# Hybrid attention encoder step: input blocks ahead of the second weight unit, value products by four heads

**Profile.** One profiled execution on the slowest core, in us unless ns is written; L12 is line 12 of the kernel. 1 busy time (PEld: TensorE's weight loads), 2 busy tenths in 40 slices (PEclk: granted clock), 3 DMA queues, 4 the chain that ended last, 5 costly groups with the idle time before them and its releaser, 6 DMA issues.

```text
span 1793.5 us, 31434 instructions
## 1 busy us (share of the span) xinstructions
PE 1756.1 (98%) x12122; PEld 1693.5 (94%) x12122; DVE 1013.3 (56%) x1526; ACT 699.0 (39%) x1368; POOL 630.0 (35%) x517
## 2 busy tenths in 40 slices
PE   7999999999999999999999999999999999999998
PEld 7999888999999999999999998789999999999997
DVE  5563445474783655747546534445658655747463
ACT  5244345313442433434431633543234333434243
POOL 1323311243134453544333232113430454544433
PEclk9999999999999999999999999999999999999999
DMA  5233513442222131221222244143321231321212
GB/s 166 91 115 128 138 70 113 143 145 81 71 77 101 54 112 52 103 83 62 79 84 71 92 130 115 62 148 128 134 71 70 80 109 49 105 83 65 100 54 89
DMA packets 65167, 171.30 MB, mean 96 GB/s; under 512 B 8216, under 2 KB 16056, under 8 KB 64888
## 3 DMA queue, kind: packets, MB, share of 16 engines
q1 hardware_dynamic: 63896, 167.73, 28.1%
q10 hardware_dynamic: 1152, 1.97, 0.3%
HBM read 151.03 MB, written 19.43 MB: 95 GB/s over the span
## 4 chain that ended last, share of the span: by engine, by line
PE 90%; DVE 4%; ACT 2%; DMA 1%; POOL 1%; issue 1%; SPq 0%; POOLq 0%; DVEq 0%; ACTq 0%
PE acc L1606 36%; PE acc L1420 12%; PE acc L1683 11%; PE psU L1683 9%; PE acc L1638 4%; PE psS L1683 3%; PE acc L1552 2%; PE psU L1371 1%; PE psU L1385 1%; PE acc L1537 1%; DMA w_raw<-in_w 1%; PE acc L1350 1%; PE psU L1400 1%; POOL w_lo L722 1%; ACT w_hi L787 1%
## 5 line engine op out<-in xcount | busy, mean ns | idle before, releaser
L722 POOL TENSOR_TENSOR w_lo<-w_raw,w_hi 128x512 fp32r<-128x512 f32 x204 | 273.7, 1362 | 638.7 <-ACT w_hi L787 638.7
L787 ACT ACTIVATE w_hi<-w_raw 128x1024 fp32r<-128x1024 f32 (+2 forms) x194 | 173.8, 897 | 426.6 <-PE acc L1606 378.8
L732 POOL TENSOR_TENSOR w_lo<-w_raw,w_hi 128x256 fp32r<-128x256 f32 (+1 forms) x160 | 132.1, 846 | 238.5 <-ACT w_hi L787 238.5
L751 POOL TENSOR_TENSOR s_raw<-w_raw 128x512 f32<-128x512 f32 x72 | 105.0, 1459 | 248.3 <-DVE s_lo L2086 109.9
L2436 DVE TENSOR_TENSOR xT<-acc,xT 128x640 f32<-128x640 f32 x88 | 72.6, 825 | 198.8 <-PE acc L1606 164.4
L807 ACT ACTIVATE s_hi<-s_raw 128x512 fp32r<-128x512 f32 x144 | 90.2, 627 | 138.8 <-POOL s_raw L751 54.0
L1420 PE MATMUL acc<-h_hi,w_hi 128*128 128x320 f32 x512 | 134.4, 344 | 2.8 <-DVE qA L2355 1.3
L2086 DVE TENSOR_TENSOR s_lo<-s_raw,s_hi 128x512 fp32r<-128x512 f32 x144 | 111.7, 790 | 41.5 <-ACT s_hi L807 41.1
L2086 DVE TENSOR_TENSOR a_lo<-w_raw,a_hi 128x512 fp32r<-128x512 f32 x108 | 119.2, 1103 | 22.6 <-ACT a_hi L807 22.1
L1606 PE MATMUL acc<-h_hi,w_hi 128*128 128x320 f32 x512 | 118.8, 313 | 2.0 <-POOL w_lo L722 2.0
L1606 PE MATMUL acc<-act_hi,w_hi 128*128 128x320 f32 x518 | 118.7, 310 | 1.0 <-POOL w_lo L732 1.0
(11 more groups left out here) (344 smaller groups left out, 4809.3 us busy)
## 6 DMA issues: line engine op xcount, KB each, us to landing
w_raw<-in_w SPq DMA_DIRECT2D x116, 512.0 KB, 3.5
w_raw<-in_w_pairs SPq DMA_DIRECT2D x72, 512.0 KB, 3.4
w_raw<-in_w SPq DMA_DIRECT2D x48, 256.0 KB, 2.5
gates<-gate SPq DMA_DIRECT2D x32, 320.0 KB, 2.2
tmp<-gates SPq DMA_DIRECT2D x32, 320.0 KB, 3.3
w_raw<-in_w SPq DMA_DIRECT2D x32, 320.0 KB, 2.7
cb_t<-in_cb_t SPq DMA_DIRECT2D x16, 256.0 KB, 3.0
cb_v<-in_cb_v SPq DMA_DIRECT2D x16, 256.0 KB, 2.7
```

The costliest lines, as they stand in the source:

```text
L722: ins = pool.tensor_tensor(w_lo[:, s, a:b], w_raw[:, s, a:b], w_hi[:, s, a:b], ALU.subtract)
L732: ins = pool.tensor_tensor(w_lo[:, n % 2, a:b], w_raw[:, n % 2, a:b], w_hi[:, n % 2, a:b], ALU.subtract)
L751: pool.tensor_tensor(part_raw[o][:, :], x, y, op).then_inc(s_sum, 1)
L787: act.activation(w_hi[:, slot, 0:cols], w_raw[:, slot, 0:cols], ACT.Copy).then_inc(s_w_hi, 1)
```

**Old kernel.**

- median of 3 runs (lowest, highest): 1793.44 us (1791.38, 1795.19)
- the profiled execution, its span: 1795.3 us, 1793.5 us
- TensorE (PE) busy: 1756.1 us, 98%
- VectorE / ScalarE / GpSimd busy: 1013.3 / 699.0 / 630.0 us
- chain that ended last, share of PE: 90%
- PE waits for `w_lo` of GpSimd (L722), whole run: 2.9 us, 5 times, longest 0.8 us
- PE waits ahead of `psS` L1794 for ScalarE `o_all`, whole run: 1.6 us, 2 times
- PE's longest single wait: 8.7 us, ahead of its first matmul

**Task.**

```python
for l in range(2):
    h = rmsnorm(x, g_mix[l])
    qa, ka, va, cq, ckv, kpe, ga, gb = split(h @ w_in[l])     # 1024 -> 3488 columns
    oa = swa_sink_attention(qa, ka, va, ...)                  # window of 2 chunks
    qb = rmsnorm(cq, g_cq[l]) @ w_uq[l]                       # 8 heads of 96, the last 32 rotated
    kv = rmsnorm(ckv, g_ckv[l]) @ w_ukv[l]                    # keys and values of 8 heads
    s = (q_nope @ k_nope + q_pe @ k_pe) * scale, hidden where chunk(key) > chunk(query)
    ob = softmax(s) @ v                                       # latent attention
    x = x + (sigmoid(ga) * (oa @ w_oa[l]) + sigmoid(gb) * (ob @ w_ob[l])) @ w_out[l]
    h = rmsnorm(x, g_ffn[l])
    x = x + (silu(h @ w_gate[l]) * (h @ w_up[l])) @ w_down[l]
y = rmsnorm(x, g_final)
```

**Change tried.** In the prologue the first weight unit is loaded and converted in two halves; the input blocks go ahead of weight unit 1; the two tiles are computed one behind the other; eleven matmuls of a constant tile are issued ahead of the first block; the squares of x come after the conversions, and the sum of squares is taken before the third tile. Weight conversions of the first tiles are moved ahead of the chain of the first norm. In the latent attention the value products of four heads are issued together, with a second buffer `pT_far` for the turned probabilities, VectorE takes the maximum two heads ahead, and the wait for the last prompt output moves behind three of the four groups of matmuls that follow.

```diff
-LEAD = 3
+FRONT = KD // 2 * P
+WARM_UP = 11
...
+        pT_far = at("pT_far", [P, 2, 512], F32, I0 + 2 * KC * KEYS_B * 4)
...
+        def turned(j):
+            return (pT if j >= J_SB or j % 4 < 2 else pT_far)[:, j % 2, :]
...
-            sp.dma_start(w_raw[:, 0, :], io["w"][0]).then_inc(w_loaded[0], 16)
+            sp.dma_start(w_raw[:, 0, 0:FRONT], io["w"][0][:, 0:FRONT]).then_inc(front_loaded, 16)
             sp.dma_start(g_norm[:, :, :], io["g_norm"]).then_inc(g_loaded, 16)
+            sp.dma_start(xT[:, 1, :], io["xT"][:, 1, :]).then_inc(x_loaded[1], 16)
+            sp.dma_start(w_raw[:, 0, FRONT:KD * P], io["w"][0][:, FRONT:KD * P]).then_inc(w_loaded[0], 16)
+            for k in (4, 6, 7):
+                sp.dma_start(xT[:, k, :], io["xT"][:, k, :]).then_inc(x_loaded[k], 16)
             sp.dma_start(w_raw[:, 1, :], io["w"][1]).then_inc(w_loaded[1], 16)
-            for k in range(KD // 2, KD):
-                sp.dma_start(xT[:, k, :], io["xT"][:, k, :]).then_inc(x_loaded[k], 16)
...
-            load(AHEAD_RAW, AHEAD_RAW % 2)
+            for n in range(AHEAD_RAW, AHEAD_RAW + 2):
+                load(n, n % 2)
...
-            for k in range(KD // 2):
+            for k in (0, 2, 3, 5):
...
+            def first_hi(n, front):
+                cols = slice(0, FRONT) if front else slice(FRONT, KD * P)
+                act.activation(w_hi[:, n, cols], w_raw[:, n, cols], ACT.Copy).then_inc(s_front_hi if front else s_w_hi, 1)
...
-            first_hi(0)
+            act.wait_ge(front_loaded, 16)
+            first_hi(0, True)
             act.wait_ge(g_loaded, 16)
             for k in range(KD):
-                if k == LEAD:
-                    first_hi(1)
+                if k == KD // 2 - 1:
+                    act.wait_ge(w_loaded[0], 16)
+                    first_hi(0, False)
                 act.wait_ge(x_loaded[k], 16)
                 act.activation(h_hi[:, k, :], xT[:, k, :], ACT.Copy, scale=g_norm[:, 0, k:k + 1]).then_inc(s_hhi, 1)
-                if k >= 4:
-                    first_square(k - 4)
-            for k in range(KD - 4, KD):
+            act.wait_ge(w_loaded[1], 16)
+            first_hi(1, True)
+            first_hi(1, False)
+            for k in range(KD):
+                if k == 2:
+                    act.wait_ge(s_w_lo, 2)
+                    act.wait_ge(acc_full, 1)
+                    high(0, AHEAD_HI)
                 first_square(k)
...
                         act.wait_ge(acc_full, l * TILES + 1)
-                        high(l, AHEAD_HI)
-                        for j in range(2):
-                            act.wait_ge(acc_full, l * TILES + (j + 1))
-                            act.activation(two(cq_raw[:, j, :]), acc2(j), ACT.Copy).then_inc(s_evac, 1)
-                        root(l, 0, psS, rstd, D_MODEL, 1 + AHEAD_HI)
+                        if l > 0:
+                            high(l, AHEAD_HI)
+                        act.activation(two(cq_raw[:, 0, :]), acc2(0), ACT.Copy).then_inc(s_evac, 1)
+                        if l > 0:
+                            raw_tile(l, 1)
+                            root(l, 0, psS, rstd, D_MODEL, 1 + AHEAD_HI)
+                        else:
+                            root_table(l, 0)
+                            high(l, 1 + AHEAD_HI)
+                            raw_tile(l, 1)
+                            root_of(l, 0, psS, rstd, D_MODEL)
+                        high(l, 2 + AHEAD_HI)
...
-                    if 1 < m < N_IN - 1:
+                    if 2 < m < N_IN - 1:
...
+            for _ in range(WARM_UP):
+                pe.matmul(psU[:, 0, 0:P], ones[:, :], ones[:, :], start=True, stop=True)
...
-                pe.wait_ge(s_pT, l * JOBS + (j + 2))
+                if h % 4 == 0:
+                    pe.wait_ge(s_pT, l * JOBS + (j + 4))
...
-                for j in range(J_B, J_SB, 2):
-                    for e in (j, j + 1):
-                        if j + 4 < J_SB:
+                for j in range(J_B, J_SB, 4):
+                    for e in range(j, j + 4):
+                        if e + 4 < J_SB:
                             score_b(l, e + 4)
                         g, k, n = gate_part(e) or (0, 0, 0)
                         if n:
                             gate_blocks(l, g, range(k, k + n))
-                        if e == j:
-                            if j >= J_SB - 4:
-                                gate_blocks(l, GATE_SB, [j - J_SB + 4])
-                            turn_b(l, j + 1)
-                    if j >= J_SB - 4:
-                        gate_blocks(l, GATE_SB, [j - J_SB + 5])
+                        if e >= J_SB - 4:
+                            gate_blocks(l, GATE_SB, [e - J_SB + 4])
+                        if e < j + 3:
+                            turn_b(l, e + 1)
                     pv_heads(l, j)
-                    if j + 2 < J_SB:
-                        turn_b(l, j + 2)
+                    pv_heads(l, j + 2)
+                    if j + 4 < J_SB:
+                        turn_b(l, j + 4)
...
+                if l > 0:
+                    if k == 0:
+                        unit_ready(l * UNITS + s)
+                    if s == 0:
+                        pe.wait_ge(s_h, h_seen + (k + 1))
+                elif k == 0:
+                    pe.wait_ge(s_front_hi, s + 1)
+                elif k == KD // 2:
+                    unit_ready(s)
                 if k == 0:
-                    unit_ready(l * UNITS + s)
                     tile_free(l * TILES + s)
-                if s == 0:
-                    pe.wait_ge(s_h, h_seen + (k + 1))
+                if l == 0 and s == 0:
+                    pe.wait_ge(s_hhi, k + 1)
                 for w, x, s0, s1 in ((w_hi, h_hi, k == 0, False), (w_hi, h_lo, False, False), (w_lo, h_hi, False, k == KD - 1)):
+                    if l == 0 and s == 0 and x is h_lo:
+                        pe.wait_ge(s_h, k + 1)
+                    if l == 0 and k == 0 and w is w_lo:
+                        pe.wait_ge(s_front_lo, s + 1)
...
-                lag = LEAD if l == 0 else KD
-                for k in range(KD + lag):
-                    if l == 0 and k == KD - 1:
-                        bias_table()
-                    if k < KD:
-                        lead_block(l, 0, k, h_seen)
-                    if k >= lag:
-                        lead_block(l, 1, k - lag, h_seen)
+                for s in range(2):
+                    for k in range(KD):
+                        if l == 0 and s == 1 and k == KD - 1:
+                            bias_table()
+                        lead_block(l, s, k, h_seen)
...
+                if l == 0:
+                    sum_of_x(l)
+                in_tile(l, 2, sum_of_x if l > 0 else None)
...
-                pe.wait_ge(s_o, l * O_GROUPS + O_SB)
                 for r in range(4):
+                    if r == 3:
+                        pe.wait_ge(s_o, l * O_GROUPS + O_SB)
...
-            first_lo(0)
+            first_lo(0, True)
             for k in range(KD):
-                if k == LEAD:
-                    first_lo(1)
+                if k == KD // 2 - 1:
+                    first_lo(0, False)
                 dve.wait_ge(s_hhi, k + 1)
                 dve.scalar_tensor_tensor(h_lo[:, k, :], xT[:, k, :], g_norm[:, 0, k:k + 1], h_hi[:, k, :],
                                          ALU.mult, ALU.subtract).then_inc(s_h, 1)
-                if k >= 6:
-                    first_add(k - 5)
-                    count += 1
-            for k in range(3, KD):
+            first_lo(1, True)
+            first_lo(1, False)
+            for k in range(1, KD):
...
+            def lat_max(l, a):
+                if J_SB <= a < JOBS - 3:
+                    new_columns(l, a + 3 - J_SB)
+                dve.wait_ge(s_scored, l * JOBS + (a + 1))
+                if a < J_SB:
+                    hidden = chain.fire(dve.memset(score_bank(a)[0:CHUNK, lat_keys(a) - CHUNK:lat_keys(a)], NEG))
+                    after(hidden)
+                mxd.fire(dve.tensor_reduce(nm[:, a % 2, 0:1], score_bank(a)[:, 0:lat_keys(a)], AX.X, ALU.max, negate=True))
+            def lat_norm(l, b):
+                sb = b % 2
+                dve.wait_ge(s_exped, l * JOBS + (b + 1))
+                inverted = chain.fire(dve.reciprocal(rd[:, sb, 0:1], den[:, sb, 0:1]))
+                after(inverted)
+                v = probs[:, sb, 0:lat_keys(b)]
+                prb.fire(dve.tensor_scalar(v, v, rd[:, sb, 0:1], None, ALU.mult))
...
-            def jobs(l, first, last, step, lead):
-                step(l, first, None)
+            def jobs(l, first, last, lead):
+                lat_max(l, first)
+                lat_max(l, first + 1)
                 for j in range(first, last):
-                    step(l, j + 1 if j + 1 < last else None, j)
+                    lat_norm(l, j)
+                    if j + 2 < last:
+                        lat_max(l, j + 2)
...
```

(59 more changed lines are left out.)

**Forecast.** TensorE was taken to bound the kernel where the change acts. The terms 5 + 1.5 + 4.5 + 2 + 1 = 14 us, less some returning as other waits, gave 13 us: 1780 us predicted, range 1775 to 1788.

**After the run.** The kernel needs nearly the same time, 0.32% less.

| | before | after |
|---|---|---|
| median (lowest, highest), 6 runs each | 1793.37 us (1788.78, 1795.19) | 1786.87 us (1786.42, 1787.69) |
| ratio, 95% interval | | 0.9968 [0.9955, 0.9981] |
| the profiled execution, its span | 1795.3 us, 1793.5 us | 1787.69 us, 1785.9 us |
| TensorE (PE) busy | 1756.1 us | 1752.5 us |

The change makes the kernel 6.5 us faster, where 13.4 us were forecast (1780 against 1793.44). The time lies in the range; the size of the gain does not hold.

What follows compares the result with a forecast made beforehand.

Steps and rivals of the forecast that it cites:

- the rival: Last two query tiles: each turn waits about 0.6 us for ScalarE's copy, 19 us in all, about 1806 us; slower: chance 0.03.
- Prologue, 5 us: First tiles: TensorE starts 2.2 us earlier, second tile ends near 21.5 instead of 26.2 us, 0.4 us gap gone: 5 us.
- The slow stretch, 2.4 us of that term: Prologue: constant matmuls put TensorE's slow first 5.6 us (0.26 against 0.15 us a matmul) into idle time, worth 2.4 us.
- Gaps for the weight's low part, 1.5 us: Behind the first tiles: moving conversions ahead of the norm's chain removes two gaps of 0.7 to 0.8 us, 1.5 us.
- Changes between kinds of matmuls, 4.5 us: Head jobs: eight of sixteen changes into value products a layer go, with slower turning behind them, about 4.5 us in two layers.
- Recovered idle time 2 us: Head jobs: maxima two heads ahead recover perhaps half of 1.4 us idle a layer; with earlier tiles' gaps 2 us in all.
- the moved wait 1 us: Head jobs: moving the wait for the last prompt output behind three of four matmul groups gives about 1 us.

**Why the prediction was right in direction and wrong in size.**

**The outcome and its main cause.** The kernel went from 1793.37 to 1786.87 us, ratio 0.9968 [0.9955, 0.9981], just under half of the 13.4 us that were forecast. The gain comes mainly from the head jobs (the 32 jobs of the prompt's latent attention in each layer), where value products by four heads together with maxima two heads ahead, and the moved wait, shorten the stretch up to the next gate block by 1.4 to 1.5 us a layer (83.34 to 81.94 us in layer 0, to 81.85 in layer 1), and from the prologue with 0.9 to 1.5 us. With groups of two and maxima one ahead put back the kernel took 1790.19 us (ratio 0.9989 [0.9979, 0.9998]), so by the medians, which come from two comparisons, more than half of the gain hangs on these two edits. The largest single part of what is missing was lost in one place: in front of the third tile TensorE waits 1.53 us for the sum of squares, and then works at a lower granted clock (0.57 and 0.50 between 24.5 and 28 us, the lower of the two levels, 1.2 instead of 2.4 GHz). With that sum put back behind four blocks of the third tile, the matmuls halfway through the fifth tile begin at 43.03 instead of 46.22 us, and the kernel took 1785.04 us (ratio 0.9958 [0.9941, 0.9975]); spans 1782.7 and 1785.9 us. The 3.2 us are the size in these two traces; the medians differ by 1.8 us.

Of the 13 us forecast, the sum had 5 for the prologue, 1.5 for two later gaps, and 4.5 + 2 + 1 = 7.5 for the head jobs. Up to the middle of the fifth tile, with one of the two gaps, 0.9 to 1.5 us arrived; up to the first gate block behind the head jobs, 2.9 us in two layers. Both parts missed, by 4 to 5 us each.

**Direction: right; the rival did not come.** That the time falls, with a chance of 0.93, came out. The way to a slower kernel was each turn waiting 0.6 us for ScalarE's copy, 19 us in all; no turn shows a wait for that copy. What came are four other waits of about 0.9 us in the whole run, 3.7 us, on VectorE's scaled probabilities at the borders of the query tiles. The rival had the reason right, that turns no longer have value products between them, but neither the place nor the engine, and five times the size.

**Prologue, 5 us: wrong, the step that failed first.** The forecast started TensorE 2.2 us earlier, let VectorE's low parts pace the first tile and ended the second near 21.5 us. That was roughly right: the start is 2.5 us earlier, and the third tile can begin at 23.04 us; about 1.5 us were mis-sized, since ScalarE waited 1.01 us for an input block, the first tile ended about 15.2 us instead of 14.5, and the bias table's matmuls stand between. The failing step was to take the third tile as ready with its weights. The diff puts the sum of squares in front of it, and the squares now come after all conversions, all but two even behind the third tile's weights: VectorE waits 1.29 us for the third square, and its additions end at 24.5 us. Six of those additions take 7.14 us, where six took 5.46 us before. The two that run while GpSimd makes a low part (16.96 to 20.1 us, 3.15 us instead of about 2.5) take 1.57 and 1.75 us; the four behind them, and all six before, take 0.82 us. The Trainium skill, in "GPSIMD Engine Reference" (Specifications), says that GpSimd and VectorE share their way to SBUF and contend when VectorE reads two SBUF inputs; these durations agree, though no run here moves either engine's work away from the other's.

**The slow stretch, 2.4 us of that term: wrong.** The forecast gave 2.4 us to putting TensorE's slow stretch into idle time, although by its own next sentence VectorE paces the first tile. Without the eleven constant matmuls (and with the sum put back) the first matmuls are slow as before the change, 0.30 us each up to 10.3 us, and yet the third tile begins only 0.46 us later, 23.50 against 23.04 us; the kernel took 1785.46 us. Where TensorE would wait for its inputs anyway, the slow rate cost almost nothing. What the forecast did not see is that the slow stretch can come again: of four traces with the 1.53 us wait three show a granted clock of 0.50 to 0.61 between 26 and 28 us and one shows 1.00; in that one the fifth tile's second half began at 44.56 instead of 46.22 us. The Trainium skill, in "TensorE: Matmul & The Clock Gate" (What's actually happening), says that half rate is the default and activity releases it, and that the same kernel can show a different number of slow matmuls from run to run; the traces agree with both: TensorE's first matmuls of the kernel before take 0.27 us and later ones 0.15, and the change of rate comes at 14.2 us in one trace of it and at 12.7 in the other.

**Gaps for the weight's low part, 1.5 us: half right.** The gap of 0.80 us ahead of the fifth tile in layer 0 is gone; it is part of the 4.6 us by which the middle of that tile comes earlier with the sum of squares put back (43.03 us, 47.67 before). In layer 1 the gap of 0.70 us for the low part at the same place became one of 0.95 us, for `cq_raw`, a scaled tile that VectorE makes: behind the wait that was removed stood another that the forecast had at nothing.

**Changes between kinds of matmuls, 4.5 us: right in what it named.** The forecast took 0.15 us for entering value products and as much for the turn behind them, eight times fewer a layer. TensorE's busy time in the head jobs of layer 0 falls from 78.00 to 75.72 us, 2.3 us a layer for eight groups fewer. Part of it returned as waits, which the next step had with the opposite sign. The Trainium skill, in "TensorEngine Tiling (Array Packing)" (Key Properties), says that a change of tiling mode drains TensorE; the 0.15 us on entering the 64-column value products agree with it.

**Recovered idle time 2 us and the moved wait 1 us: wrong.** The forecast saw 1.4 us of idle time in the last query tile and let the maxima two heads ahead recover half of it. But 0.81 us of it are the wait for the last output, which it counted again as the moved wait, and the rest, 0.60 us with 0.20 us in the tile before, waits for ScalarE's copies, which stay (0.9 us) with groups of two and maxima two ahead: 1.6 us in two layers, less than the 2 us that were to be recovered. Idle time up to the matmuls behind the heads did not fall but rose, from 79.61 - 78.00 = 1.6 to 77.63 - 75.72 = 1.9 us a layer, although the 0.81 us wait for the last output had gone from it. With four heads turned in a row, TensorE waits 0.99 and 0.92 us at two borders of query tiles; with groups of four and the maxima one head ahead it is 2.6 us in three waits, and that kernel took 1790.66 us. (All three of these kernels hold the changed prologue.) With groups of two and the maxima two ahead the kernel took 1789.20 us, and with neither 1790.19 us, where the kernel before took 1792.36 us in the same comparison. So the maxima two ahead recover no idle time of before; they only keep part of what the groups of four would lose. The moved wait brings the matmuls behind it forward by 0.9 us (79.61 to 78.72 us, with groups of two and maxima one ahead), but the next gate block by 0.3 us: that block needs a low part that GpSimd can make only after ScalarE's copy of the same output and conversion (0.47 us of waiting at that block after the change).

**What two traces give for the whole.** Against a second trace of the kernel before (span 1791.0 us) the changed kernel's span is 5.1 us shorter: 0.9 in the prologue (47.10 to 46.22 us at the middle of the fifth tile), 1.5 in layer 0 and 3.15 in layer 1 from the first gate block of the head jobs to the merge of the branches (200.37 to 340.25 us against 199.51 to 337.90, and 1081.93 to 1223.21 against 1079.94 to 1218.07), and 0.4 given back between. In layer 1, 1.6 us of the 3.15 lie behind the head jobs, in the sample jobs, where that trace of before waits 1.5 us once ahead of a score; kernels with either number of maxima show 0 to 0.9 us there, so whether this belongs to the change is open; against the first trace of before, with 0.9 us there, layer 1 gives 2.5 us. That first trace held 2.5 us more in all, no part of the change: 0.6 in the prologue and 3.5 around a weight unit that landed late in layer 1 (2.58 us of waiting instead of 0.62, and a granted clock down to 0.50 behind it), less 1.6 behind it.

**What to carry to other kernels.**

When a change makes the first tiles earlier, follow everything that the next tile waits for to its new time, side results too: a reduction that was hidden behind half a tile becomes the bound when it is asked for ahead of the tile. Grouping matmuls of one kind saves their changes (0.30 us a group here), but it takes away the work that hid other engines at the borders; price both together, since neither half of this change moved the next gate block by more than 0.1 us alone. Count each wait once: a stretch's idle time can hold the very wait that another term of the sum removes. And take a second trace of the kernel before ahead of explaining a difference of 2 or 3 us in one place.

**What the runs showed of the hardware that was not expected.**

A wait of only 1.5 us, in a stretch of dense matmuls, was followed in three of four traces by about 3 to 4 us at the lower granted clock (0.50 to 0.61), which cost 1.7 us on top of the wait, by the one trace in which the same wait had no such tail. In one of the three the granted clock was also down to 0.68 between 10.3 and 14.2 us, after the eleven constant matmuls and with no wait of TensorE over 0.4 us since 6.4 us. Two VectorE additions that ran beside GpSimd's subtraction took 1.57 and 1.75 us instead of 0.82.
